# The chunked scan of a state-space mixer, rebuilt: exponents from 32-row matmuls, masks multiplied in pairs, the two directions' states stepped apart

## The chip, the cores and the metric

The kernel runs on all 8 cores of one Trainium2 chip. Every core runs the same program on its own 1280 tokens (cores 0 and 1: one latent sequence of 1024 tokens and one context sequence of 256; cores 2 to 7: five context sequences of 256). No core talks to another. The metric is the device time of the slowest core in microseconds (us). In the text PE is TensorE, ACT ScalarE, DVE VectorE, POOL GpSimd, and SP the engine that only issues transfers.

## The reference, cut to what matters

The model has four layers; layers 0 and 2 mix tokens with a bidirectional state-space scan (SSD), layers 1 and 3 with a Fourier mixer, and an MLP follows each. The change is in the SSD layers alone. What is computed there, for each direction, in chunks of 128 tokens, 4 groups of 8 heads:

```python
dA = dtc * A
cs = jnp.cumsum(dA, axis=2)
seg = cs[:, :, :, None] - cs[:, :, None, :]
decay = jnp.exp(jnp.where(mask, seg, -jnp.inf))           # 128 x 128 per head and chunk
CB = jnp.einsum("bclgn,bcsgn->bclsg", Cc, Bc)
y_diag = jnp.einsum("bclsg,bclsgr,bcsgr,bcsgrp->bclgrp", CB, decay, dtc, xc)
states = jnp.einsum("bclgn,bclgr,bclgrp->bcgrpn", Bc, decay_to_end * dtc, xc)
# h = h * chunk_decay + states, chunk after chunk; h_starts is h before each chunk
y_off = jnp.einsum("bclgn,bcgrpn,bclgr->bclgrp", Cc, h_starts, jnp.exp(cs))
# y = y_f + y_b + d_skip * x, then * SiLU(z), RMSNorm, and the linear map w_out
```

## The kernel before, in words

Each engine has its own instruction list, written out by hand, and the lists meet only in semaphores; an engine works its list strictly in order. An SSD layer runs through these stages:

1. Norm and modulation of the input (`stats`, `modulate`); the small projection for dt; the first six tiles of z (`z(0)` to `z(5)`), each 24 matmuls over 1280 tokens. Beside them ACT and DVE make the tables of dt and of the running sums `cs`.
2. `heads` (L606): the tables `cs` and `negu`, split into a bfloat16 high and low part, are transposed by matmuls against the identity, 20 of them in 6 rounds of one PSUM buffer, each round copied out by DVE (L1243), into `cshlT` and `nuhlT`, in which each of 128 rows is one (part, direction, head).
3. 24 projections with their convolution, and the transposes of x, B and C·B to token-major tiles.
4. The last tiles of z, `z(6)` to `z(15)`. Under the last eight of them the states of head group 0 are made, for both directions, ten chunks each.
5. The main loop of 40 blocks. Block y is head group g = y // 10 and chunk c = y % 10. A block has four units u = 4y + q: direction d = q % 2, half of the group's heads hq = q // 2.
6. The closing norm (`gst`, `gbc`) and the linear map `w_out` in eight output tiles.

One unit of the main loop goes like this. `seg(u)` (PE): the exponents of 4 heads, 512 columns, come from four matmuls of 128 columns (a column of the selection matrix `ecol` broadcast, against `cshlT`), one of 512 columns with `nuhlT`, and one of 512 columns that adds the mask `negm`: six matmuls over all 128 rows. `decay(u)` (ACT, L1063) takes exp out of PSUM into LT, 128x512. `mix(u)` (DVE, through the helper at L1126) multiplies by C·B into MT. `y_within(u)` (PE) is four matmuls of 128 columns with 64-column weights, written to two halves of the PSUM partitions. There are two PSUM banks for the exponents, so `seg(u)` waits for `decay(u - 2)`.

Beside the units a block has: `y_open` (PE), four matmuls that put d_skip·x, made by POOL (L395), into the block's PSUM tile; `y_before(y + 1, d)` (PE), one 512-column matmul of C with the state before the chunk, into the one bank `OB`, and `scale_before` (DVE), which takes it out of OB; `y_close` (PE), eight matmuls of 128 columns that add these; `gate` (DVE). The second use of OB waits for the first one's `scale_before`.

In blocks 0 to 29 the states of the next head group are made, one chunk per direction per block. One step of a state is: `state_start` (ACT, L844) copies the running state out of PSUM to one of 24 slots `hst`; every second step `state_keep` (ACT) copies it for the output too; `state_decay` (DVE) multiplies it in PSUM by the chunk's decay; `weigh` (POOL, L367) makes the weighted x; `state_add` (PE) adds a 512-column matmul. The order on each engine in block y is:

- PE: q=0: seg(4y+2), y_open, y_within(4y), y_before(y+1,0); q=1: seg(4y+3), y_within(4y+1); q=2: seg(4y+4), y_within(4y+2), state_add(d=1), y_before(y+1,1); q=3: seg(4y+5), y_within(4y+3), state_add(d=0), y_close.
- ACT: decay(4y+2), state d=1, decay(4y+3), state d=0, decay(4y+4), decay(4y+5), the squares for the norm in three blocks of ten.
- DVE: mix(4y+2), gate(y-1), state_decay(d=1), mix(4y+3), scale_before(y+1,0), state_decay(d=0), mix(4y+4), `weight` (L1337, the norm's weights on the finished part of the group, in three blocks of ten), mix(4y+5), scale_before(y+1,1).
- POOL: the skip product of block y, then two `weigh`.
- SP: stores of kept states and loads of initial ones.

All matmuls are recorded at one line, L430, all DVE tensor-tensor operations at L1126, copies of ACT at L844; every tile of SBUF is a view of one tensor named `arena`, and PSUM is `pa` (exponents, block output, OB) and `pm` (the running states, transposes).

## Time and profile before

| what | us |
|---|---|
| median of 3 runs (lowest to highest) | 3024.23 (3022.41 to 3024.75) |
| the profiled execution: its time | 3027.71 |
| the profiled execution: its span on the slowest core (core 7) | 3025.9 |
| spans of the other cores | 3012.7 to 3022.9 |
| busy on core 7: PE / DVE / ACT / POOL | 2539.8 / 1174.6 / 1025.0 / 533.9 |
| granted clock of PE, mean on core 7 | 0.940 |
| main loop of layer 0, of layer 2 | about 287 and 286 |

The span is the time from the first to the last instruction of a core; the time of the run lies 1.8 us above the longest span. The busy time of PE is that of its records, which overlap (a matmul's record runs on while the next one streams), so its share says little of how full PE is; what it waits for says more. The main loops are 19% of the span.

### The profile page before, as it was taken

To read this page: it belongs to the slowest core of one execution; us is meant where nothing else is said; L and a number is where in the kernel's file an instruction comes from. 1 tells how busy PE (TensorE), PEld (TensorE's weight loads), DVE (VectorE), ACT (ScalarE), POOL (GpSimd) and SP (SyncE) were. 2 spreads that over 40 slices of the span, in tenths; PEclk is the share of its full clock that TensorE was granted. 3 is DMA by queue.
4 is the path that set the end of the run, shared out by engine and by line. 5 is a ranking of instruction groups with operands and counts; after the bars stand their busy time and mean duration, and the time that the engine had idled before them with its cause. 6 is when DMAs were issued, how large, how long until landed. Compare 5 with 4: busy or idle time off the path is not lost.

```text
span 3025.9 us, 45262 instructions; the slowest of 8 cores (3012.7 to 3025.9 us)
## 1 busy us (share of the span) xinstructions
PE 2539.8 (84%) x17006; PEld 1345.0 (44%) x17006; DVE 1174.6 (39%) x1624; ACT 1025.0 (34%) x1307; POOL 533.9 (18%) x542
## 2 busy tenths in 40 slices
PE   0588788887799969899977888888989996979996
PEld 0344444444355524355534444444435552435553
DVE  0366288842332131332123645887333212133202
ACT  0556455530421041522033655655142103142201
POOL 1001444301112100011200015442002210001110
PEclk9799899998799989899988998999989998989998
DMA  9234421107699940299952435111339994025562
GB/s 176 33 49 52 67 71 65 54 25 92 70 115 118 100 93 1 28 117 116 145 78 35 46 52 86 61 54 40 53 49 113 117 100 98 1 28 63 59 60 77
DMA packets 415664, 215.90 MB, mean 71 GB/s; under 512 B 189792, under 2 KB 395744, under 8 KB 415456
## 3 DMA queue, kind: packets, MB, share of 16 engines
q0 software_dynamic: 391840, 151.28, 45.7%
q1 hardware_dynamic: 23616, 61.74, 6.0%
q8 instruction: 144, 2.36, 0.3%
q14 instruction: 64, 0.52, 0.1%
HBM read 332.78 MB, written 31.46 MB: 120 GB/s over the span
## 4 chain that ended last, share of the span: by engine, by line
PE 70%; ACT 10%; issue 8%; DVE 8%; DMA 4%; DVEq 0%; ACTq 0%; POOL 0%; POOLq 0%; SPq 0%
PE pa L430 65%; PE pm L430 5%; DVE arena L1126 4%; DVE arena L1123 2%; DMA arena<-ada_w 2%; ACT arena L865 2%; ACT arena L854 2%; ACT arena L984 2%; ACT arena L1063 1%; DMA arena<-ssd_w_out 1%; DVE arena L1182 1%; ACT arena L844 1%; ACT arena L859 0%; ACT arena L857 0%; DVE arena L1337 0%
## 5 line engine op out<-in xcount | busy, mean ns | idle before, releaser
L430 PE MATMUL pa<-arena 128*128 128x512 bf16 (+3 forms) x14426 | 2385.7, 324 | 226.1 <-DVE arena L1126 93.0
L430 PEld LDWEIGHTS pa<-arena 128*128 128x128 bf16 (+1 forms) x14426 | 1230.6, 100 | 1320.8 <-issue 484.1
L1126 DVE TENSOR_TENSOR arena<-arena 128x512 bf16<-128x512 bf16 (+5 forms) x568 | 419.9, 748 | 533.6 <-ACT arena L888 391.3
L430 PE MATMUL pm<-arena 128*128 128x2 bf16 (+3 forms) x2580 | 239.3, 216 | 236.1 <-DMA arena<-ada_w 71.2
L1123 DVE SCALAR_TENSOR_TENSOR arena<-pa,arena 128x1279 f32<-128x1279 f32 (+2 forms) x160 | 202.4, 1282 | 593.6 <-PE pa L430 505.0
L854 ACT ACTIVATE arena<-arena 128x1280 bf16<-128x1280 f32 x72 | 86.9, 1262 | 803.0 <-PE pa L430 799.2
L888 ACT ACTIVATE arena<-pa 128x1280 f32<-128x1280 f32 x128 | 158.4, 1237 | 412.2 <-PE pa L430 412.2
L430 PEld LDWEIGHTS pm<-arena 128*128 128x128 bf16 x2580 | 130.7, 100 | 335.8 <-issue 299.6
L1063 ACT ACTIVATE arena<-pa 128x512 bf16<-128x512 f32 x320 | 190.8, 598 | 249.5 <-PE pa L430 239.1
L1126 DVE TENSOR_TENSOR arena<-pa,arena 128x512 bf16<-128x512 f32 (+2 forms) x304 | 196.0, 645 | 145.9 <-PE pa L430 145.3
L844 ACT ACTIVATE arena<-pm 128x512 bf16<-128x512 f32 (+2 forms) x370 | 210.1, 595 | 125.0 <-PE pm L430 124.8
L1123 DVE SCALAR_TENSOR_TENSOR arena<-arena 128x256 f32<-128x256 f32 (+3 forms) x210 | 173.9, 878 | 173.3 <-ACT arena L859 107.4
L343 POOL DMA_DIRECT2D arena<-mlp_w x128 | 129.6, 1013 | 565.1 <-PE pa L430 523.7
L343 POOL DMA_DIRECT2D arena<-ada_w x96 | 84.2, 880 | 820.4 <-PE pm L430 608.5
L367 POOL TENSOR_TENSOR arena<-arena 128x512 bf16<-128x512 bf16 x160 | 168.1, 1057 | 298.8 <-PE pm L430 283.5
L1126 DVE TENSOR_TENSOR pm<-pm,arena 128x512 f32<-128x512 f32 x160 | 110.0, 691 | 67.6 <-ACT arena L844 67.1
L343 POOL DMA_DIRECT2D arena<-ssd_w_in x50 | 43.7, 874 | 461.5 <-PE pa L430 381.1
L865 ACT ACTIVATE arena<-arena 128x1024 bf16<-128x1024 f32 (+1 forms) x128 | 99.0, 821 | 24.1 <-DVE arena L1123 22.7
L395 POOL TENSOR_TENSOR arena<-arena 128x512 bf16<-128x512 bf16 x80 | 84.1, 1051 | 117.0 <-PE pa L430 117.0
L971 ACT ACTIVATE arena<-pa,arena 128x1280 f32<-128x1280 f32 x48 | 68.1, 1418 | 58.1 <-PE pa L430 58.1
L984 ACT ACTIVATE arena<-arena 128x1280 bf16<-128x1280 f32 x48 | 60.5, 1261 | 5.6 <-DVE arena L1126 5.6
L945 ACT ACTIVATE arena<-pa 128x1280 bf16<-128x1280 f32 x32 | 39.1, 1235 | 66.5 <-PE pa L430 66.4
(36 smaller groups left out, 285.4 us busy)
## 6 DMA issues: line engine op xcount, KB each, us to landing
arena<-mlp_w POOLq DMA_DIRECT2D x128, 512.0 KB, 8.9
arena<-ada_w POOLq DMA_DIRECT2D x96, 512.0 KB, 7.9
st_out<-arena SPq DMA_DIRECT2D x80, 256.0 KB, 2.0
arena<-ssd_w_in POOLq DMA_DIRECT2D x32, 512.0 KB, 6.2
arena<-xT SPq DMA_DIRECT2D x16, 640.0 KB, 7.7
arena<-ssd_w_out POOLq DMA_DIRECT2D x16, 512.0 KB, 11.9
arena<-dftA SPq DMA_DIRECT2D x16, 512.0 KB, 6.8
x_spill<-arena SPq DMA_DIRECT2D x8, 640.0 KB, 7.8
```

What stands on the lines that cost most here:

```text
L343: pool.dma_start(out=dst, in_=src.rearrange("(k p) n -> p k n", p=128)).then_inc(S[w], tick(w, by=16))
L367: pool.tensor_tensor(out=h8(xwt[d][k % 2]), in0=h8(x_tm[g][:, c, :]), in1=perhead(wst, d, c, g), op=ALU.mult).then_inc(S["xw"], tick("xw", ...
L395: pool.tensor_tensor(out=h8(xD[y % 2]), in0=h8(x_tm[g][:, k, :]), in1=d_bc[:, g * 8:(g + 1) * 8].unsqueeze(2).to_broadcast([128, 8, 64]), ...
L430: return pe.matmul(out, lhsT, rhs, start=start, stop=stop, skip_group_check=True)
L844: return act.activation(out=out, in_=in_, func=AF.Copy)
L854: act.activation(out=sqb[k % 2], in_=src[:, k, :], func=AF.Square).then_inc(S["sq"], tick("sq", q, k))
L865: ins = act.activation(out=hT[:, k, r0:r1], in_=tmpf[k % 2][:, r0:r1], func=AF.Identity, bias=mb[:, b_off + k, u:u + 1])
L888: act.activation(out=rt[ft % 2], in_=PA[ft % 2][:, 0:T], func=AF.Relu).then_inc(S["rt"], tick("rt", i, ft))
L984: act.activation(out=out, in_=cvb[t % 2], func=AF.Silu).then_inc(S["cvs"], tick("cvs", j, t))
L1063: act.activation(out=LT[u % 2], in_=SEG[u % 2], func=AF.Exp).then_inc(S["lt"], tick("lt", j, u))
L1123: return dve.scalar_tensor_tensor(out=out, in0=in0, scalar=scalar, in1=in1, op0=op0, op1=op1)
L1126: return dve.tensor_tensor(out=out, in0=in0, in1=in1, op=op)
```

## The change

What it does, part by part:

- **Exponents.** The tables are staged so that each head group and each (head half, direction) has 32 rows of its own: a table `segL[g]` (128 rows, 1280 columns) and `segR[g]` (128 rows, 512 columns). The exponents of 4 heads are then one matmul over 32 rows and 512 columns, and the mask one over 128 rows. Units go in pairs v = 2y + hq: `seg(v)` issues the 32-row matmul of direction 0 and of direction 1, side by side, each to its own bank, then the two masks.
- **LT and MT** are now 128x1024, two each. ACT still takes exp in two instructions of 512; DVE's `mix(v)` is one instruction of 1024 that waits for both.
- **Skip term.** Instead of a product for each block, POOL makes a diagonal 128x1024 once per group (`skip_diagonal`), and `y_within(v)` has twelve matmuls with 64-column weights (for each of 4 heads: the diagonal, direction 0, direction 1, all three on the same half of the partitions); `y_open` goes.
- **States.** Direction 1 is still ten steps ahead (step y + 10 in block y); direction 0 is only two ahead (step y + 2 in block y, up to y = 37). Steps at which the state starts from zero by the layout of the sequences skip the start copy, the decay and the block's `y_before`; steps that start from an initial state scale the loaded tile directly. Slots `hst`: 13 instead of 24.
- **Order in a block.** All four lists are rewritten (below).
- **Transposes of the tables** (`head_rows`) move from a stage of their own between the weights' k-steps of `z(4)` and `z(5)`: 56 matmuls in 16 rounds over two PSUM buffers, copied out by ACT and DVE in turn. DVE clears the staging tiles first (2 large and 14 small memsets).
- **Norm's weights**: out of the loop, 16 instructions of 1280 columns behind it; the first output tile of `w_out` waits for them one by one, and `gbc` (the broadcast of the norm) moves behind that first tile.

The core of the diff:

```diff
+                def seg(v):
+                    y, hq = v // 2, v % 2
                     g, c = y // 10, y % 10
...
-                    for hh in range(4):
-                        mm(out[:, hh * 128:(hh + 1) * 128], ecol[:, jj0 + hh:jj0 + hh + 1].to_broadcast([128, 128]),
-                           cshlT[:, ck], hh == 0, False)
-                    mm(out.rearrange("p (h l) -> p h l", h=4), nuhlT[:, ck],
-                       ecol[:, jj0:jj0 + 4].unsqueeze(2).to_broadcast([128, 4, 128]), False, False)
-                    mm(out, ident, negm[d], False, True).then_inc(S["seg"], tick("seg", j, u))
...
+                    for d in range(2):
+                        rows32 = slice(32 * (2 * hq + d), 32 * (2 * hq + d) + 32)
+                        if v:
+                            pe.wait_ge(S["lt"], at("lt", j, 2 * v - 2 + d))
...
+                        mm(SEG[d], segL[g][rows32, c * 128:(c + 1) * 128], segR[g][rows32, :], True, False)
+                    for d in range(2):
+                        mm(SEG[d], ident, negm[d], False, True).then_inc(S["seg"], tick("seg", j, 2 * v + d))
...
+                    pe.wait_ge(S["mt"], at("mt", j, v))
                     for hh in range(4):
...
+                        mm(out, xh, diagD[g % 2][:, hl, :], hl < 2, False)
+                        for d in range(2):
+                            ins = mm(out, xh, MT[v % 2][:, d * 512 + hh * 128:d * 512 + (hh + 1) * 128], False, False)
+                    ins.then_inc(S["ydone"], tick("ydone", j, v))
```

The new loop on PE, ACT and DVE:

```diff
                 for y in range(40):
+                    seg(2 * y + 1)
+                    y_within(2 * y)
+                    if y < 39:
+                        y_before(y + 1, 0)
+                    if y < 30:
+                        state_add(1, y + 10)
+                    if y < 39:
+                        seg(2 * y + 2)
+                    y_within(2 * y + 1)
+                    if y >= 2:
+                        gated_squares(y - 2)
+                    if y < 39:
+                        y_before(y + 1, 1)
+                    if y < 38:
+                        state_add(0, y + 2)
+                    y_close(y)
...
                 for y in range(40):
+                    decay(4 * y + 2)
+                    decay(4 * y + 3)
+                    if y <= 30:
+                        state_keep(1, y + 9)
+                    if y < 30:
+                        state_start(1, y + 10)
+                    if y < 39:
+                        decay(4 * y + 4)
+                        decay(4 * y + 5)
+                        state_keep(0, y + 1)
+                    if y < 38:
+                        state_start(0, y + 2)
+                    if y:
+                        gated_squares(y - 1)
...
                 for y in range(40):
+                    mix(2 * y + 1)
+                    if y < 30:
+                        state_decay(1, y + 10)
+                    if y:
+                        gate(y - 1)
+                    if y < 39:
+                        scale_before(y + 1, 0)
+                        mix(2 * y + 2)
+                    if y < 38:
+                        state_decay(0, y + 2)
+                    if y < 39:
+                        scale_before(y + 1, 1)
```

What a state step waits for, and the new places of the transposes and of the broadcast:

```diff
+                def state_add(d, n):
+                    pe.wait_ge(S["xw"], at("xw", j, d, n))
+                    if not fresh(d, n):
+                        pe.wait_ge(S["kc"], at("kc", j, d, n))
+                    elif n:
+                        pe.wait_ge(S["ho"], at("ho", j, d, n - 1))
...
-                z(4)
-                z(5)
+                z(4, head_rows)
+                z(5, lambda ki: head_rows(8 + ki))
...
+                    linear(ot % 2, wv, 0, 16, 0, ygT, True, True, ("yn", j) if ot == 0 else None).then_inc(
+                        S["wo"], tick("wo", j, ot))
                     release(n, "wo", j, ot)
+                    if ot == 0:
+                        pe.wait_ge(S["gst"], at("gst", j))
+                        for b, (r0, r1) in enumerate(RANGES):
```

## Rows read from the trace of the kernel before

**Rows 1.** Busy time by stage: start:end, length, each engine's busy time, PEclk, DMA.
```profile
350.00:366.00 16.00, 11.33 (x56) 5.55 (x54) 4.96 (x8) 6.88 (x11) 11.19 (x11) 0.85 0.41 77
366.00:653.00 287.00, 235.69 (x2231) 129.33 (x2230) 221.35 (x376) 158.42 (x279) 104.08 (x99) 0.97 0.23 56
...
1847.00:2133.00 286.00, 235.99 (x2245) 129.92 (x2244) 220.67 (x376) 159.59 (x281) 104.42 (x100) 0.97 0.23 56
```
**Rows 2.** Waits between 375 and 640 us: who waited for whom, total, times, longest.
```profile
ACT arena L1063 <- PE pa L430: 109.9, 107, 2.1
...
DVE arena L1126 <- ACT arena L1063: 52.0, 71, 2.0
...
PE pa L430 <- DVE arena L1126: 40.3, 60, 2.2
```
**Rows 3.** Timeline around one block (block 6): start, us, engine, what, idle before.
```profile
426.71 2.26 PE L430 MATMUL pa<-arena 128*128 128x512 bf16 x21 [0.66 <-DVE arena L1126]
...
427.89 0.60 ACT L1063 ACTIVATE arena<-pa 128x512 bf16<-128x512 f32 x1 [1.06 <-PE pa L430]
428.39 0.59 ACT L844 ACTIVATE arena<-pm 128x512 bf16<-128x512 f32 x1
428.66 0.43 DVE L1126 TENSOR_TENSOR arena<-arena 128x512 bf16<-128x512 bf16 x1 [0.17 <-ACT arena L1063]
...
429.01 0.68 DVE L1126 TENSOR_TENSOR arena<-pa,arena 128x512 bf16<-128x512 f32 x1
...
429.61 0.69 DVE L1126 TENSOR_TENSOR pm<-pm,arena 128x512 f32<-128x512 f32 x1
...
429.84 1.26 PE L430 MATMUL pa<-arena 128*128 128x512 bf16 x11 [0.54 <-DVE arena L1126]
...
431.57 1.04 POOL L367 TENSOR_TENSOR arena<-arena 128x512 bf16<-128x512 bf16 x1 [1.09 <-PE pm L430]
431.79 1.10 DVE L1126 TENSOR_TENSOR arena<-arena 128x512 bf16<-128x512 bf16 x1 [1.02 <-ACT arena L1063]
```
**Rows 4.** PE's timeline cut to single matmuls of that block.
```profile
427.15 0.59 PE L430 MATMUL pa<-arena 128*128 128x512 bf16 x2
...
427.67 0.30 PE L430 MATMUL pa<-arena 128*64 128x128 bf16 x4
...
431.26 0.22 PE L430 MATMUL pa<-arena 128*128 128x128 bf16 x1
431.26 0.39 PE L430 MATMUL pa<-arena 128*128 128x128 bf16 x4
```
**Rows 5.** Groups by shape (xcount | busy us, mean ns): whole span, then 375 to 594.9 us, then a stage.
```profile
L1126 DVE TENSOR_TENSOR arena<-arena 128x640 f32<-128x640 f32 x10 | 7.9, 822 | 3.2 <-ACT arena L954 1.9 <-ACT arena L950 1.0 <-DVE arena L1221 0.3
L1126 DVE TENSOR_TENSOR arena<-arena 128x320 bf16<-128x320 f32 x8 | 3.5, 488 | 0.3 <-DVE arena L1126 0.3
...
L1063 ACT ACTIVATE arena<-pa 128x512 bf16<-128x512 f32 x119 | 71.2, 598 | 89.1 <-PE pa L430 88.9
...
594.90:656.80 61.90, 52.37 (x538) 29.86 (x535) 38.84 (x80) 27.94 (x46) 8.34 (x8) 1.00 0.10 32
```
**Rows 6.** Stage rows as in rows 1, for what PE did before its clock fell or held.
```profile
446.50:449.90 3.40, 1.80 (x17) 0.97 (x16) 3.40 (x7) 2.17 (x4) 1.30 (x2) 1.00 0.34 125
490.90:494.30 3.40, 1.21 (x15) 0.62 (x11) 3.40 (x7) 1.41 (x3) 1.05 (x1) 1.00 0.20 77
494.30:497.70 3.40, 3.40 (x21) 1.70 (x20) 2.42 (x5) 2.17 (x4) 0.73 (x1) 0.50 0.21 80
774.20:777.60 3.40, 1.37 (x8) 0.45 (x6) 2.92 (x3) 3.04 (x3) 0.88 (x1) 1.00 0.57 60
```
**Rows 7.** Timeline of the way into the loop of layer 0.
```profile
361.95 0.59 PE L430 MATMUL pm<-arena 128*128 128x512 bf16 x1 [0.72 <-DVE pm L1126]
...
367.30 1.08 ACT L1063 ACTIVATE arena<-pa 128x512 bf16<-128x512 f32 x2
...
380.80 1.72 PE L430 MATMUL pa<-arena 128*128 128x128 bf16 x22
```
**Rows 8.** Timeline of the table transposes and of the tables' start.
```profile
110.59 0.89 DVE L1126 TENSOR_TENSOR arena<-pm,arena 128x512 f32<-128x512 f32 x2 [6.16 <-PE pm L430]
...
152.26 0.39 PE L430 MATMUL pm<-arena 128*128 128x128 bf16 x4
...
158.95 10.90 PE L430 MATMUL pa<-arena 128*128 128x512 bf16 x48
```
**Rows 9.** Timeline behind the loop of layer 0.
```profile
655.72 1.14 DVE L1337 TENSOR_SCALAR arena<-arena 128x512 bf16<-128x512 bf16 x4
...
656.94 0.69 DVE L1126 TENSOR_TENSOR arena<-pa,arena 128x512 bf16<-128x512 f32 x1
...
661.22 2.08 PE L430 MATMUL pm<-arena 32*128 32x512 f32 x4 [1.56 <-ACT arena L1105]
...
665.21 44.99 PE L430 MATMUL pa<-arena 128*128 128x512 bf16 x240
```

More of the change, by code:

```diff
@@ new lines, in store @@
+                def store(d, n):
+                    if n % 2:
+                        g, c, sto = n // 10, chunk_of(d, n), "st_h%d" % d
+                        sp.wait_ge(S["ho"], at("ho", j, d, n))
+                        sp.dma_start(out=st_d[c // 2, j, d][:, g * 512:(g + 1) * 512], in_=H[d]).then_inc(
+                            S[sto], tick(sto, j, n, by=16))
+                load(0, 0)
+                load(1, 0)
+                for n in range(9):
+                    store(1, n)
+                    if n == 3:
+                        load(1, 1)
@@ L296, in states @@
+                load(0, 1)
+                for y in range(40):
+                    if y <= 30:
+                        store(1, y + 9)
+                    if y < 39:
+                        store(0, y + 1)
+                    if y % 10 == 3 and y < 20:
+                        load(1, y // 10 + 2)
+                    if y % 10 == 9 and y < 20:
+                        load(0, y // 10 + 2)
+                    if y % 10 == 9:
+                        gy = y // 10
                         sp.wait_ge(S["Y"], at("Y", j, 10 * gy + 9))
@@ L578, in ssd, with z @@
                 zw = [0, None]
-                def z(zt):
+                def z(zt, between=None):
                     if zt % 2 == 0:
@@ L726, in y_open @@
[L726 to L741 removed]
+                state_open()
@@ L959, in ssd @@
                     for d in range(2):
-                        ins = copy(dv[:, 0, d], src[:, d])
+                        ins = copy(staged(w, d, 0), by_quarter(src, d))
                     ins.then_inc(S["taba"], tick("taba", j, "h%d" % w))
-                for zt in range(2, 6):
-                    sz(zt)
+                sz(2)
+                sz(3)
+                for u in range(0, 8, 2):
+                    head_rows(u)
+                sz(4)
+                for u in range(8, 16, 2):
+                    head_rows(u)
+                sz(5)
                 def conv_open(t):
@@ L1048, in state_start @@
                         act.wait_ge(S["tr"], at("tr", j, 71))
-                    copy(hst[slot], src).then_inc(S["hbf"], tick("hbf", j, g, d, c))
-                for k in range(NCH):
-                    for d in (1, 0):
-                        if k:
-                            state_keep(0, k - 1, d)
-                        state_start(0, k, d)
-                    if k < 8:
-                        sz(8 + k)
+                    copy(hst[slot], Hin[d] if loaded(d, n) else HB[d]).then_inc(S["hbf"], tick("hbf", j, d, n))
@@ L1291, in ssd @@
                 tm(23)
-                def state_decay(g, k, d):
-                    c = chunk_of(d, k)
-                    dve.wait_ge(S["hbf"], at("hbf", j, g, d, c))
-                    if k and kept(d, k - 1):
-                        dve.wait_ge(S["ho"], at("ho", j, g, d, chunk_of(d, k - 1)))
-                    tt(h8(HB[d]), h8(HB[d]), perhead(kcd, d, c, g), ALU.mult).then_inc(S["kc"], tick("kc", j, g, d, c))
-                for k in range(NCH):
-                    for d in (1, 0):
-                        state_decay(0, k, d)
@@ new lines, in ssd, with mix @@
+                for n in range(NCH):
+                    state_decay(1, n)
+                    if n >= 8:
+                        state_decay(0, n - 8)
+                def mix(v):
+                    g, c = v // 20, v // 2 % 10
+                    dve.wait_ge(S["lt"], at("lt", j, 2 * v + 1))
+                    if v >= 2:
+                        dve.wait_ge(S["ydone"], at("ydone", j, v - 2))
+                    tt(MT[v % 2].rearrange("p (h l) -> p h l", h=8), LT[v % 2].rearrange("p (h l) -> p h l", h=8),
+                       CBT[g][:, c, :].unsqueeze(1).to_broadcast([128, 8, 128]), ALU.mult).then_inc(
+                           S["mt"], tick("mt", j, v))
@@ L1422, in _consts @@
     cbm[:, CB_NEGM + 512:CB_NEGM + 1024] = np.tile(nb, (1, 4))
-    for jj in range(64):
-        cbm[jj, CB_ECOL + jj] = 1.0
-        cbm[64 + jj, CB_ECOL + jj] = 1.0
     d = np.arange(256)
```

499 lines of the change are left out of this document (224 added, 275 removed).

## The prediction, made before the changed kernel ran

> **What bounds the kernel now.** I read the stage table first: the two main loops take 287 and 286 us, and in them PE's records are busy 236 us, DVE's 221, ACT's 158 and POOL's 104 [rows 1]. None is full, so the order of the waits decides. Second, the waits: ACT waits for PE 110 us, DVE for ACT 52, and PE for DVE 40 [rows 2]. That is a ring, PE to ACT to DVE to PE, and not an engine at its limit.
>
> Third, the ring itself in the timeline [rows 3]. At 426.71 PE starts the `y_before` that DVE released; behind it stands a `seg`, whose last matmul starts 0.65 later (0.21 for `y_before`, four of 128 columns at 0.055, one of 512 at 0.21) [rows 3, 4]. Its record runs 0.38, ACT starts 0.15 later (427.89), exp takes 0.60, DVE starts 0.17 later (428.66), the mix 0.43 with the next start 0.34 on (429.01), `scale_before` 0.68, and PE starts 0.15 later. Sum 0.65 + 0.38 + 0.15 + 0.60 + 0.17 + 0.34 + 0.68 + 0.15 = 3.12; the row at 429.84 says 3.13. The second half of the block has the same ring, but its mix takes 1.10 instead of 0.43: it stands behind POOL's product (431.57 to 432.61) [rows 3]. So 3.13 + 0.67 = 3.80, and a block takes 6.93. Over blocks 1 to 29 some are longer: 119 exps in 219.9 us, four a block, make 7.39 a block; the last ten take 61.9, or 6.2 [rows 5]. From the first block's close to the last's I count 29 x 7.36 + 61.9 = 275 us.
>
> **The new ring.** The order decides. In block y PE issues seg(2y+1) and, after y_within(2y) and y_before, must wait in `state_add` of direction 1 before it can issue seg(2y+2). That add waits for `state_decay`, which DVE has behind mix(2y+1), which waits for both exps of seg(2y+1). So from one pair of exponents to the next all runs in line, with nothing of the next pair in flight. The second half is the same with direction 0, and `y_close` stands behind its add as well. Before, `seg` was two units ahead of `y_within`, and both adds and y_close lay in the shadow of the ring. Link by link:
>
> - 32-row pair, then the switch back to 128 rows: no row shows a 32-row bfloat16 matmul. Bounds: the two side by side 0.215 (one 512-column matmul's step, 0.59 - 0.38 [rows 4]), one after the other 0.43. I take 0.215, by the nearest row: 64-column weights on two halves of the partitions, four matmuls in 0.30, two and two side by side, where single ones of 128 columns would need 0.22 + 3 x 0.055 = 0.39 [rows 4]. The switch: after a 512-column matmul at 427.36 (427.15 + 0.21) the next would start at 427.58 but starts at 427.67, 0.09 late [rows 4]; I take 0.095 each way. Together 0.31.
> - first mask 0.38, to ACT 0.15; first exp's step 0.50 (427.89 to 428.39), second exp 0.60; to DVE 0.17 [rows 3].
> - mix of 1024 elements: not in the trace. Bounds 0.43 (as for 512) and 0.86 (twice). A DVE operation takes 488 ns at 320 elements and 822 at 640, so some 150 ns are fixed [rows 5]; 0.15 + 2 x 0.28 = 0.71, next start 0.62 on.
> - decay 0.69, to PE 0.15, add 0.215, switch 0.095 [rows 3, 4].
>
> Sum: 0.31 + 0.38 + 0.15 + 0.50 + 0.60 + 0.17 + 0.62 + 0.69 + 0.15 + 0.215 + 0.095 = 3.88 for the first half; the second has the eight matmuls of y_close more, 0.44: 4.32. A block: 8.20, against 6.93. In blocks with an even number ACT also keeps a state before it starts the next, 0.50 more ahead of the decay, of which 0.37 comes out (the start copy ends 2.92 into the half, the decay could have begun 2.72 in, and 0.17 to DVE); the steps that start from zero need no decay and save 1.0; loaded ones neither. The rest is hidden: PE has some 1.6 us spare in each half, which covers the twelve matmuls of y_within (0.8, even with no two side by side), y_before and the squares' matmuls; DVE's gate and scale_before (0.6 each) lie behind the decay, ACT's squares behind the start copy. POOL starts `weigh` when an add ends and is through 1.2 us into the next half, while the mix starts 2.1 us in: the 0.67 of contention goes, already so in the sum.
>
> Blocks 1 to 29: 29 x 8.20 = 237.8, 18 halves x 0.37 = 6.7, six starts from zero -6, and block 0 had one of these: 239. Blocks 30 to 37 have no add of direction 1: the first half is bound by the exponents' banks (0.31 + 0.38 + 0.15 + 0.50 + 0.60 + 0.15 = 2.1), 2.1 + 4.32 = 6.4, with the same corrections 51; blocks 38 and 39 take 9. Sum 299, so **+24 us per loop**.
>
> **PE's clock.** The loop now runs at a granted clock of 0.97 to 1.00 [rows 1, 5]. In one stretch PE was busy 1.80 of 3.40 us and kept 2.4 GHz; at 490.90 (1.21) and 774.20 (1.37) it went to 1.2 GHz in the next, and a stretch fully busy brought it back [rows 6]. In the new ring PE streams less than half the time in the halves with a kept state, so such falls come often. At 1.2 GHz a 512-column record is 0.59 instead of 0.38 [rows 7], so a half costs 0.21 more for the pair, 0.21 for the mask, 0.21 for the add, every second one 0.44 for y_close: 0.85 on 4.1. With a fifth of the loop's 299 us at the lower level: 299 x 0.2 x 0.21 / 1.21 = 10, **+10**; bounds 0 and the whole loop.
>
> **Outside the ring.**
> - Way in: from the first exp (367.30) to the first y_close (380.80) 13.5 us [rows 7], with contended mixes and states opened and kept in between. Now: bank wait 1.24, a half from zero 2.9, 3.9 to the second add and 0.2: 8.3, and 1.5 for the low clock there. **-4**; bounds 0 and -5.
> - Table transposes: the stage from 152.26 to 158.95 goes, 6.7 us; 56 matmuls x 0.055 = 3.1 come between z's matmuls, with copies of 0.7 behind each pair of k-steps of 0.56: **-3**, 0 if the copies pace them. DVE's memsets (7168 elements in the two large ones, at one element a nanosecond by the slope of rows 5, 7 us, and 1.5 to 2.5 for 14 small ones) fall into the 6.16 us in which DVE waits ahead of dt [rows 8], with PE's z(0) and z(1) behind it: 0, at most 3 late.
> - Tail: from the last gate (656.94) to `w_out` 8.3 us [rows 9]. Now the first weight (0.5 to 0.7 after the gate's 0.69) releases the first output tile 1.5 in, and `gbc`, 4.0 (661.22 to 665.21), stands behind that tile: **-3**. The 16 multiplies of 1280 step by at most 2.5 x 0.285 = 0.71 [rows 9], against PE's k-step of 44.99 / 80 = 0.56: up to 2.4 lost.
>
> Sum per layer 24 + 10 - 4 - 3 - 3 = +24, for two layers **+48**. On the execution's own 3027.7 (span 3025.9 and 1.8 around it) that is 3076; it stood 3.5 above the median, so for the median 3024.2 + 48 = **3072 us**.
>
> At the 32-row matmuls two rules bear on the sum. The Trainium skill, TensorEngine Tiling (Array Packing), Key Properties, says that a change of tiling mode drains the engine, which speaks against a pair between full-array matmuls; the 0.09 above is that, and 0.19 a pair would be the price by it. The Trainium skill, TensorE: Matmul & The Clock Gate, Part 3, says that matmuls on distinct row groups run side by side; no row here shows it, and by it the pair costs what I took.
>
> **The rivals.**
> - *Faster: PE's work is the bound.* A block's columns fall from 11776 to 10240; if the loop follows them, 275 x 0.87 = 239, -36, and with the -10 outside, two layers make -92: 2932. For: PE has the highest busy share [rows 1]. Against: PE waits for DVE in every half block [rows 3], and the new order puts more behind that wait. It decides if PE still finds its next exponents issued ahead of the decay's wait. Chance 0.12.
> - *The pair runs one after the other*, each on the whole array: 0.215 more in each half whose banks are both free, 68 of them: +15 per layer, 3102. For: the only row of matmuls side by side has them on column halves, not on row groups [rows 4]. Chance 0.18.
> - *The clock stays at 1.2 GHz through most of the loop*, because PE's 32-row matmuls and gaps do not bring it back: 38 blocks x 1.8 = 68 instead of 10 per layer: 3188. For: the fall after 1.37 busy of 3.40 [rows 6]. Against: at the lower level PE's own work, some 9 us in a block of 10, is nearly without gaps, which brought it back at 494. Chance 0.10.
> - *What comes back outside equals the loop's loss* (memsets free, way in -5, a mix of 0.5): within 0.2%. Chance 0.03.
>
> The forecast has 0.57. A difference of 0.2%, 6 us, is about what a measurement can tell from none. Faster 0.12, same 0.03, slower 0.85. The range, 3030 to 3195, takes in the serial pair and the low clock, and at its lower end a mix of 0.43 (-0.28 a half, -21 a layer); it leaves out the faster case and some 0.05 above.
>
> **What would show it.** A block of the new loop should take 8.2 (8.6 to 9 with kept states) to block 29, 6.4 to 6.8 after; in the timeline each `state_add` should be the matmul that PE waits for, on DVE, with a pair of exponents right behind; the two 32-row records should start within some ns of each other and the mix read 0.7; POOL should be clear of the mixes; the granted clock of the loop should be near 0.9; `w_out` should start 1.5 us behind the last gate. The prediction is wrong if PE's waits for DVE shrink, or if a block is under 7.

## The result and the profile after

| | before | after |
|---|---|---|
| median, us (lowest to highest; 4 runs each on one chip) | 3024.49 (3022.41 to 3026.97) | 3136.22 (3129.76 to 3400.33) |
| ratio after / before, 95% interval | | 1.0362 (1.0339 to 1.0385) |
| profiled span, slowest core | 3025.9 (core 7) | 3137.9 (core 5) |
| main loop of layer 0, of layer 2, first `y_close` to last | 275.4, 272.9 | 337.3, 332.1 |

The kernel became slower by 112 us (110 by the ratio), not by 48; the time lies inside the range. In some executions of every kernel one die ran at a lower granted clock and the run was longer (the 3400.33 is one); ratios are made without them.

The page of after: its head, the granted clock in 40 slices, and the two groups that now hold the loop.

```profile
span 3137.9 us, 42300 instructions; the slowest of 8 cores (3112.4 to 3137.9 us)
...
PEclk9799767787699989999998995768889998999998
...
L475 PE MATMUL pm<-arena 128*128 128x2 bf16 (+3 forms) x2640 | 257.3, 219 | 391.5 <-DVE pm L1160 181.8
L1097 ACT ACTIVATE arena<-pa 128x512 bf16<-128x512 f32 x320 | 173.9, 595 | 381.8 <-PE pa L475 370.7
```

PE waits 182 us in the span for DVE ahead of a matmul into `pm`, the running states; ACT waits 371 us for the exponents. The clock's row has a hollow under each loop, at 5 to 8. The waits of layer 0's loop, the successors of [rows 2]:

```profile
POOL arena L403 <- PE pm L475: 199.3, 54, 8.6
ACT arena L1097 <- PE pa L475: 144.0, 55, 4.0
DVE arena L1160 <- ACT arena L1097: 130.1, 55, 3.8
...
PE pm L475 <- DVE pm L1160: 71.4, 45, 2.2
```

ACT waited 110 us here before, DVE 52, PE 40. PE's wait is now for `pm`, so it is `state_add` waiting for `state_decay`, no longer `y_before` waiting for OB. Every engine waits longer, once in each half block: the sign of one ring with nothing else in flight. The stage rows of core 5 (start:end, length, busy PE, PEld, DVE, ACT, POOL, clock, DMA), the first of the kernel before, cover the loops from the first `y_close` to the last; [rows 1] begin with the first exp, on core 7:

```profile
378.00:654.00 276.00, 229.13 (x2207) 126.67 (x2205) 216.01 (x373) 153.35 (x270) 96.86 (x92) 0.99 0.21 52
...
370.00:707.00 337.00, 243.03 (x1702) 100.95 (x1700) 155.92 (x244) 147.95 (x270) 70.14 (x65) 0.71 0.15 45
1915.00:2248.00 333.00, 237.74 (x1709) 99.50 (x1706) 155.91 (x245) 147.95 (x270) 71.13 (x66) 0.73 0.14 45
...
385.00:640.00 255.00, 180.79 (x1216) 74.21 (x1214) 115.42 (x181) 111.03 (x203) 60.00 (x57) 0.68 0.13 43
```

DVE has 60 us less work than before (156 against 216) and the loop takes 62 more. The clock was 0.99 and is 0.71 and 0.73. Only two levels occur in these loops, so a loop at 0.71 has spent 58% of its time at 1.2 GHz. Two half blocks in the timeline, at 2.4 GHz, answer [rows 3]:

```profile
507.16 0.38 PE L475 MATMUL pm<-arena 128*128 128x512 bf16 x1 [1.10 <-DVE pm L1160]
507.47 0.09 PEld L475 LDWEIGHTS pa<-arena 32*128 32x128 bf16 x2 [0.24 <-issue]
507.47 2.68 PE L475 MATMUL pa<-arena 32*128 32x512 bf16 x21
507.69 1.04 POOL L403 TENSOR_TENSOR arena<-arena 128x512 bf16<-128x512 bf16 x1 [4.12 <-PE pm L475]
507.79 0.11 PEld L475 LDWEIGHTS pa<-arena 128*128 128x128 bf16 x2 [0.23 <-issue]
508.32 1.00 PEld L475 LDWEIGHTS pa<-arena 128*64 128x64 bf16 x16 [0.42 <-issue]
508.33 1.08 ACT L1097 ACTIVATE arena<-pa 128x512 bf16<-128x512 f32 x2 [2.30 <-PE pa L475]
...
509.59 0.69 DVE L1160 TENSOR_TENSOR arena<-arena 128x1024 bf16<-128x1024 bf16 x1 [1.39 <-ACT arena L1097]
...
510.20 0.69 DVE L1160 TENSOR_TENSOR pm<-pm,arena 128x512 f32<-128x512 f32 x1
...
511.03 0.38 PE L475 MATMUL pm<-arena 128*128 128x512 bf16 x1 [0.89 <-DVE pm L1160]
...
515.73 0.38 PE L475 MATMUL pm<-arena 128*128 128x512 bf16 x1 [2.23 <-DVE pm L1160]
```

The ring, link by link: add at 507.16, pair at 507.47, masks at 507.79, exps 508.33 to 509.41, mix 509.59, decay 510.20, next add 511.03. The 3.87 us agree with the 3.88 worked out, and the second half, with a kept state, takes 4.70 against 4.32 + 0.37. One half earlier, at the lower clock, the adds stand at 501.79 and 507.16:

```profile
499.30:506.00 6.70, 4.67 (x27) 1.95 (x26) 2.27 (x4) 4.90 (x9) 1.04 (x1) 0.50 0.11 42
...
501.79 0.59 PE L475 MATMUL pm<-arena 128*128 128x512 bf16 x1 [2.02 <-DVE pm L1160]
```

This is a second half, with `y_close` and without a kept state, for which 4.32 were worked out at 2.4 GHz: 5.37 is 1.05 more. So the links of the ring were known to a hundredth, and the size was missed at the clock.

### The profile page after: what moved, and what is told of

It is laid out like the page before. It is cut to its first block, busy times and chain, and to the rows that moved or that the text cites. A ratio compares the mean times of both kernels' runs of the same rounds, so it can differ in the third digit from the quotient of the medians.

```text
span 3137.9 us, 42300 instructions; the slowest of 8 cores (3112.4 to 3137.9 us)
## 1 busy us (share of the span) xinstructions
PE 2567.2 (82%) x16026; PEld 1292.4 (41%) x16026; DVE 1073.6 (34%) x1404; ACT 1008.3 (32%) x1291; POOL 464.3 (15%) x470
## 4 chain that ended last, share of the span: by engine, by line
PE 68%; ACT 12%; issue 8%; DVE 8%; DMA 3%; ACTq 1%; DVEq 0%; POOL 0%; POOLq 0%; SPq 0%
PE pa L475 63%; PE pm L475 6%; DVE pm L1160 3%; ACT arena L1097 3%; DVE arena L1157 3%; ACT arena L880 2%; DMA arena<-ada_w 2%; ACT arena L890 2%; ACT arena L901 2%; ACT arena L1029 2%; DVE arena L1160 1%; DMA arena<-ssd_w_out 1%; DVE arena L1216 1%; ACT arena L895 0%; ACT arena L893 0%
## 5 line engine op out<-in xcount | busy, mean ns | idle before, releaser
L475 PE MATMUL pa<-arena 128*128 128x512 bf16 (+2 forms) x13386 | 2404.1, 347 | 154.0 <-ACT arena L901 38.5
L475 PEld LDWEIGHTS pa<-arena 128*128 128x128 bf16 (+2 forms) x13386 | 1168.3, 106 | 1291.9 <-issue 529.1
L1160 DVE TENSOR_TENSOR arena<-arena 128x1024 bf16<-128x1024 bf16 (+4 forms) x408 | 336.4, 840 | 761.6 <-ACT arena L924 392.8
L475 PE MATMUL pm<-arena 128*128 128x2 bf16 (+3 forms) x2640 | 257.3, 219 | 391.5 <-DVE pm L1160 181.8
L475 PEld LDWEIGHTS pm<-arena 128*128 128x128 bf16 x2640 | 136.7, 100 | 528.0 <-issue 499.4
L1097 ACT ACTIVATE arena<-pa 128x512 bf16<-128x512 f32 x320 | 173.9, 595 | 381.8 <-PE pa L475 370.7
L880 ACT ACTIVATE arena<-pm 128x512 bf16<-128x512 f32 (+3 forms) x370 | 212.9, 594 | 142.7 <-PE pm L475 142.6
L403 POOL TENSOR_TENSOR arena<-arena 128x512 bf16<-128x512 bf16 x160 | 167.1, 1048 | 580.9 <-PE pm L475 566.0
L1160 DVE TENSOR_TENSOR arena<-pa,arena 128x512 bf16<-128x512 f32 (+2 forms) x288 | 179.7, 643 | 152.3 <-PE pa L475 137.1
L1160 DVE TENSOR_TENSOR pm<-pm,arena 128x512 f32<-128x512 f32 x128 | 88.8, 695 | 75.6 <-ACT arena L880 75.4
L1219 DVE CAST arena<-pa 128x1280 bf16<-128x1280 f32 x8 | 11.9, 1492 | 111.9 <-PE pa L475 111.9
```

The source lines that it names most:

```text
L403: pool.tensor_tensor(out=h8(xwt[d][n % 2]), in0=h8(x_tm[g][:, c, :]), in1=perhead(wst, d, c, g), op=ALU.mult).then_inc(S["xw"], tick("xw", ...
L475: return pe.matmul(out, lhsT, rhs, start=start, stop=stop, skip_group_check=True)
L880: return act.activation(out=out, in_=in_, func=AF.Copy)
L1097: act.activation(out=LT[v % 2][:, d * 512:(d + 1) * 512], in_=SEG[d], func=AF.Exp).then_inc(S["lt"], tick("lt", j, u))
L1160: return dve.tensor_tensor(out=out, in0=in0, in1=in1, op=op)
```

## The experiments

All times are medians with the ratio to the kernel before on the same chip. The loops are of core 5; the clock is the granted one, each loop's mean from its first `y_close` to its last (before: 0.99, 0.99).

| run | edit | us | ratio (95%) | loops | clock |
|---|---|---|---|---|---|
| after | | 3136.2 | 1.0362 (1.0339 to 1.0385) | 337, 332 | 0.71, 0.73 |
| e1 | 4 matmuls of zeros in PE's wait | 3061.6 | 1.0115 (1.0096 to 1.0133) | 303, 302 | 0.98, 0.98 |
| e10 | 2 of them | 3082.4 | 1.0176 (1.0151 to 1.0202) | 313, 309 | 0.91, 0.91 |
| e11 | 4 of them, 32 rows each | 3185.6 | 1.0518 (1.0488 to 1.0549) | 357, 358 | 0.72, 0.70 |
| e3 | full rows instead of 32 | 3096.6 | 1.0232 (1.0210 to 1.0254) | 320, 322 | 0.86, 0.83 |
| e4 | mask behind each 32-row matmul | 3236.0 | 1.0692 (1.0673 to 1.0711) | 387, 390 | 0.59, 0.59 |
| e8 | e4 and e1 together | 3089.1 | 1.0202 (1.0185 to 1.0219) | 313, 313 | 0.99, 0.99 |
| e5 | one pair of two ahead of its add | 3031.2 | 1.0014 (1.0004 to 1.0024) | 288, 289 | 0.80, 0.78 |
| e2 | both pairs ahead | 2895.6 | 0.9566 (0.9549 to 0.9583) | 221, 219 | 0.98, 0.99 |
| e6 | e2 and e4 | 2926.3 | 0.9659 (0.9634 to 0.9685) | 228, 229 | 0.97, 0.96 |
| e7 | e2 and e3 | 2884 | 0.9531 (0.9512 to 0.9550) | 219, 218 | 0.99, 0.99 |
| e9 | e2, POOL clear of the mixes | 2876.0 | 0.9497 (0.9459 to 0.9535) | 211, 211 | 1.00, 0.99 |

(For e7 the time is the ratio times the 3026.0 of the kernel before on that chip.)

**The clock or the ring? (e1, e10)** PE gets work that needs nothing, in the wait ahead of each add:

```diff
+                def idle_work(n):
+                    for _ in range(n):
+                        mm(PQ, zeros_b, cb[:, 0:512], False, False)
...
                     if y < 30:
+                        idle_work(4)
                         state_add(1, y + 10)
...
                     if y < 38:
+                        idle_work(4)
                         state_add(0, y + 2)
```

> The changed kernel with four 512-column matmuls of zeros, added into the PSUM bank of the squares (they change no value), ahead of each state_add in the main loop: 68 places a layer, 4 x 0.215 = 0.86 us in PE's wait of some 1.6 us. Theory 1 (the loop's extra time beyond the ring is PE's clock at 1.2 GHz in its waits): the granted clock of the loops rises from 0.70 to over 0.95, a half block reads 3.9 and 4.3 (4.7 with a kept state) throughout, each loop takes about 300 instead of 335 us, and the run some 3136 - 70 = 3065 us. Rival (the clock is not what lengthens the loop, the matmuls that release it are late for another reason): the added work costs or changes nothing, 3136 to 3200 us.

Measured 3061.6. The stage rows of core 5:

```profile
380.00:600.00 220.00, 170.12 (x1385) 72.38 (x1384) 112.42 (x176) 107.86 (x198) 59.72 (x55) 0.99 0.14 50
1900.00:2150.00 250.00, 198.23 (x1646) 85.02 (x1644) 129.80 (x204) 123.81 (x227) 58.10 (x55) 1.00 0.14 51
```

With the clock back the loops take 303 and 302 us, against the 299 of the prediction's sum of links; PE does more and the kernel is 75 us faster. So of the loops' growth 28 and 29 us (303.1 against 275.4, 302.0 against 272.9) are the ring and 34 and 30 the clock. With two matmuls instead of four:

> The changed kernel with two matmuls of zeros of 512 columns ahead of each state_add instead of four. The ring's links at 2.4 GHz are unchanged, so between the two known ends, 3136 us with none (loops at 0.67 to 0.71 of full clock) and 3062 with four (0.99 to 1.00). Theory: the clock follows PE's share of the time in its wait: loop clock near 0.85, loops near 317, 3095 us (3070 to 3120). Rival 1: two are as good as four: 3062 to 3070, clock 0.97 or more. Rival 2: two do nothing for the clock: 3125 or more.

It came to 3082.4, between the two ends and nearer to the full filling, with the loop's clock at 0.91 where 0.85 was expected. The clock follows by degrees, and 0.91 costs 10 and 7 us a loop.

**Does the form of the matmuls count? (e3, e4, e8, e11)** In e3 both 32-row matmuls are replaced by 128-row ones of identity and mask; the exponents are left out of the sum.

```diff
-                        mm(SEG[d], segL[g][rows32, c * 128:(c + 1) * 128], segR[g][rows32, :], True, False)
+                        mm(SEG[d], ident, negm[d], True, False)
```

> The changed kernel with the two 32-row matmuls of a pair replaced by two of 128 rows (the identity against the mask once more; the exponents themselves are left out). They cannot stand side by side (+0.215 us a half) but need no switch there (-0.19), so at the same clock the ring is the same within 0.03 us. Theory A (the low clock comes from the waits alone): granted clock of the loops stays near 0.70 and the run near 3136 us. Theory B (the 32-row matmuls do less to hold the clock than full ones): the clock rises, to 0.85 or more, and the run takes 3070 to 3100 us.

It ran at 3096.6, 40 us under the changed kernel. Core 5's loops hold 28 of that (320 and 322 against 337 and 332), which is about what their clock gives, 0.86 and 0.83 against 0.71 and 0.73: by the prediction's price 18 and 11 (an estimate). The rows of the first loop of e3 and, below it, of e4:

```profile
368.00:688.00 320.00, 212.77 (x1709) 102.54 (x1710) 156.44 (x245) 147.94 (x270) 71.19 (x66) 0.86 0.17 49
...
370.00:757.00 387.00, 313.48 (x1707) 120.53 (x1706) 156.58 (x245) 156.06 (x270) 71.17 (x66) 0.59 0.13 39
```

But e3 changes two things at once: the rows, and PE's streaming time with 128 rows, which grows by two 512-column matmuls a half. That is as much as e10's two matmuls of zeros add, and they brought 0.91. So e3 alone does not say whether the 32-row matmuls hold the clock less or the full ones simply add to it; e11 below does. In e4 the second `for d in range(2):` of `seg` goes, so that each mask stands directly behind its own 32-row matmul:

```diff
                         mm(SEG[d], segL[g][rows32, c * 128:(c + 1) * 128], segR[g][rows32, :], True, False)
-                    for d in range(2):
                         mm(SEG[d], ident, negm[d], False, True).then_inc(S["seg"], tick("seg", j, 2 * v + d))
```

> The changed kernel with each mask directly behind its own 32-row matmul (32 rows, mask, 32 rows, mask). The pair no longer stands side by side and there are two more switches a pair. Ring at 2.4 GHz: the second mask ends at 0.31 + 0.215 + 0.095 + 0.215 + 0.095 + 0.38 = 1.31 and its exp can start at 1.46 instead of 1.34, so +0.12 a half, 150 halves in both layers: +18 us, 3154. If the grouping is worth more than that (the first mask also late, or the clock lower), 3170 and up; if it is worth nothing, 3136.

It ran at 3236.0: 100 us more, not 18. The clock fell to 0.59; why a mask in between lowers it was not separated from the pair's standing one after the other. To see whether the shape changes themselves or the clock cost this, e8 adds e1's filling:

> Closed ring as in the changed kernel, each mask directly behind its own 32-row matmul, and four matmuls of zeros with 512 columns ahead of each state_add, in PE's wait. Theory 1 (the 100 us that the mask between cost were PE's clock): the granted clock of the loop comes back to 0.97 or more, and by durations at 2.4 GHz the second exp starts 0.12 us later in a half block (1.555 against 1.435 after the pair's start): 78 x 0.12 = 9 us a loop, 3062 + 18 = 3080 us, loops near 312. Rival 2 (the changes of shape cost much more than 0.1 us each and are in line): loops 330 or more with the clock at 1: 3115 or more. Rival 3 (more changes of shape hold the clock down whatever PE does in its wait): loop clock under 0.85, 3180 or more.

3089.1, and loops of 313, with the clock at 0.99 (forecast 3080 and 312): for the most part the clock. Against e1, 27 of the 100 us are left. Its timeline (core 7) gives the plain price of a mask in between:

```profile
471.42 0.09 PEld L475 LDWEIGHTS pa<-arena 32*128 32x128 bf16 x1 [0.24 <-issue]
...
471.73 0.10 PEld L475 LDWEIGHTS pa<-arena 128*128 128x128 bf16 x1 [0.23 <-issue]
...
472.06 0.09 PEld L475 LDWEIGHTS pa<-arena 32*128 32x128 bf16 x1 [0.23 <-issue]
...
472.37 0.10 PEld L475 LDWEIGHTS pa<-arena 128*128 128x128 bf16 x1 [0.23 <-issue]
472.69 1.22 PEld L475 LDWEIGHTS pa<-arena 128*64 128x64 bf16 x17 [0.23 <-issue]
```

Each weight load stands 0.31 to 0.33 behind the last, 1.27 us for the four; in the changed kernel pair and masks take 0.85 (507.47 to 508.32). The difference of 0.42 fits the 0.215 of a second pass and two more shape changes of 0.10. The Trainium skill, TensorEngine Tiling (Array Packing), Key Properties, says that changing the tiling mode drains the engine; this trace agrees, with about 0.10 us a change. In the closed ring without filling the same edit made the loops 49 and 58 us longer. The cleanest test of the form is e11: e1's filling, but with 32 rows.

```diff
-                        mm(PQ, zeros_b, cb[:, 0:512], False, False)
+                        mm(PQ, zeros_b[0:32, :], cb[0:32, 0:512], False, False)
```

> As the kernel with four matmuls of zeros of 512 columns ahead of each state_add, but these four have 32 rows each (32-row weights of 128 columns) instead of 128, on the same row group, so that they follow one another and take as many of PE's cycles. Theory A (what PE does in its wait counts for the granted clock by time alone, whatever its rows): loops at 0.97 or more, 3062 to 3072 us as with 128 rows; a change of shape in each wait is hidden. Theory B (32-row matmuls hold the clock less than full ones, which e3 and e4 point to): the loop's clock stays at 0.85 or below, loops 315 or more, 3090 us or more; if they count as nothing, 0.7 and 3130.

```profile
380.00:600.00 220.00, 203.28 (x1149) 72.82 (x1149) 94.37 (x147) 88.07 (x162) 49.55 (x46) 0.68 0.13 44
1900.00:2150.00 250.00, 229.71 (x1237) 80.50 (x1237) 104.05 (x162) 97.88 (x180) 65.29 (x60) 0.65 0.24 54
...
L475 PE MATMUL pa<-arena 32*128 32x512 bf16 x303 | 99.5, 500 | 0.0
```

These are core 5's. PE's records cover 203 of 220 us, more than in e1 (170), and yet the clock stays at 0.68 and 0.65; over the whole loops it is 0.72 and 0.70, as without any filling (0.71 and 0.73). The same columns over 128 rows had brought these stretches to 0.99 and 1.00. Theory B holds, at its far end: as far as the clock shows, the 32-row matmuls count as nothing. Their own time at 1.2 GHz lengthens the ring, and the run ends at 3185.6. The Trainium skill, TensorE: Matmul & The Clock Gate, Part 1, says that the throttled state is the default and that activity releases it; here PE was active and stayed throttled, so the measurement decides that not all activity releases it.

**Opening the ring (e5, e2, e6, e7, e9).** e2 moves each pair ahead of the add:

```diff
+                seg(1)
                 for y in range(40):
-                    seg(2 * y + 1)
                     y_within(2 * y)
                     if y < 39:
                         y_before(y + 1, 0)
+                        seg(2 * y + 2)
                     if y < 30:
                         state_add(1, y + 10)
-                    if y < 39:
-                        seg(2 * y + 2)
...
                         y_before(y + 1, 1)
+                        seg(2 * y + 3)
                     if y < 38:
                         state_add(0, y + 2)
```

> The changed kernel with PE's list alone reordered: in each half block the next pair of exponents is issued ahead of the state_add (seg(1) ahead of the loop, seg(2y+2) before the add of direction 1, seg(2y+3) before the add of direction 0). Theory (the ring through mix, decay and state_add is what the order made): a half is then bound by the exponents' banks, 2.1 us, or by PE's own work, 2.6 us, a block by 5.2 to 6.2 us, a loop by 210 to 250 us, the run 2900 to 2980 us, faster than the kernel before. Rival 1 (the ring is not made by the order, since the state chain of each direction is itself as long): no faster than 3100. Rival 2 (PE's clock stays low): 3000 to 3060.

2895.6, just under the range: the ring is gone, and the kernel beats both. Its waits in the loop (375 to 535 us) and its largest DVE group:

```profile
ACT arena L1097 <- PE pa L475: 43.4, 36, 3.5
...
PE pm L475 <- DVE pm L1160: 21.4, 42, 0.8
DVE arena L1160 <- ACT arena L1097: 19.1, 20, 2.6
...
L1160 DVE TENSOR_TENSOR arena<-arena 128x1024 bf16<-128x1024 bf16 x56 | 55.6, 993 | 26.2 <-ACT arena L1097 19.1 <-PE pa L475 6.4
```

e5 moves only `seg(2 * y + 2)`:

```diff
+                    if y < 39:
+                        seg(2 * y + 2)
                     if y < 30:
                         state_add(1, y + 10)
-                    if y < 39:
-                        seg(2 * y + 2)
```

> The changed kernel with only the even-numbered pairs moved: seg(2y+2) issued ahead of direction 1's state_add, seg(2y+1) left behind direction 0's. Theory (the ring): the half whose pair is still behind its add keeps its 3.9 us to the decay; in the other the next exponents are already under way when the add waits, and DVE's own row decides (gate 0.6, scale_before 0.68, mix 0.62, decay 0.69), so that a block at 2.4 GHz takes some 7.0 us instead of 8.2 and a loop 264; with the granted clock of the loop up to about 0.85 because PE waits less, about 275, against 335 in the changed kernel: 3136 - 2 x 60 = 3016 us (2990 to 3045). Rival 1: both halves are one ring and the first opening frees it all: near 2895 as with both pairs moved. Rival 2: a single closed half keeps PE's clock down (0.7), and most of the gain fails: 3070 or more.

3031.2, within its range, with loops of 288 and 289 for the 275 expected, since the clock came to 0.80 and 0.78 and not to 0.85. One closed half of two still costs 67 and 70 us a loop against e2, and this kernel merely equals the one before. e6 and e7 repeat e4 and e3 in the open ring:

> Both pairs moved ahead of the adds, and each mask directly behind its own 32-row matmul instead of behind the pair. It adds two changes of tile shape a pair (0.19 us) and sets the two 32-row matmuls one after the other (0.215): 0.4 us of PE's time in each half block. Theory (with the ring open PE has slack and its clock stays up): PE's busy share goes from 0.82 to about 0.9 of the loop, the exponents come 0.1 to 0.4 late in halves that wait for DVE anyway: 2895 + 15 = 2910 us (2895 to 2935), loop clock 0.95 or more. Rival: the mask between the 32-row matmuls brings the clock down here too, as it did with the ring closed: loop clock under 0.85, 2960 us or more.

> Both pairs moved ahead of the adds, and the 32-row matmuls replaced by 128-row ones of identity and mask; the exponents themselves are left out of the sum, so that the output differs. Theory B (in the closed ring the full-row form gained 40 us by the granted clock alone): with the ring open the clock is at 0.98 anyway, and two 128-row matmuls one after the other cost what the pair and its two changes of shape cost (0.43 against 0.405): within 10 us of 2895. Rival A (the full-row form is faster in itself, by changes of shape that cost more than 0.1): 2875 or less.

2926 and 2884, +31 and −12 us against e2, where in the closed ring the same edits made +100 and −40. PE has little to wait for and the clock stays up. e6's loops are 8 and 10 us longer than e2's and its two ways in 2.7 each, about the plain price; e7's loops are only 2 and 1 us shorter, so most of its 12 lie outside the loops and say nothing of the form. e9 looks for the next bound: a mix of 1024 takes 0.69 alone (509.59 above), but 0.99 on average in e2, where it starts while POOL's product runs.

```diff
                     if y < 30:
+                        if y >= 2:
+                            pool.wait_ge(S["mt"], at("mt", j, 2 * y - 2))
                         weigh(1, y + 10)
                     if y < 38:
+                        if y >= 2:
+                            pool.wait_ge(S["mt"], at("mt", j, 2 * y - 1))
                         weigh(0, y + 2)
```

> Both pairs moved ahead of the adds, and in addition POOL's product for a state two blocks on waits until the next mix is through, instead of starting with the end of the add. In the version with the pairs moved, 56 mixes take 993 ns on average where one alone takes 0.69, and DVE is busy 131 of 160 us. Theory: DVE's row with the mix beside POOL's product paces the half blocks: 0.30 less a mix, 60 of them in blocks with products, 18 us a loop and 36 in all: 2859 us (2850 to 2875), mixes at about 700 ns. Rival 1: PE (131 of 160) or ACT's step takes over after the first tenths: 2880 to 2895. Rival 2: the product now comes late for the add: 2900 or more.

```profile
L1164 DVE TENSOR_TENSOR arena<-arena 128x1024 bf16<-128x1024 bf16 x57 | 41.4, 726 | 31.2 <-ACT arena L1101 21.0 <-PE pa L479 10.1
...
POOL arena L403 <- DVE arena L1164: 94.4, 55, 5.6
...
PE pm L479 <- DVE pm L1164: 19.2, 34, 0.8
```

(All from 375 to 535 us; L1164, L1101 and L479 are L1160, L1097 and L475 of the others.) The mixes fell to 0.73, near what was expected, and the run to 2876.0, 5.0% under the kernel before: a gain of 20 us of the 36 forecast, 1 us outside its range. DVE's idle time ahead of the mixes grew from 26 to 31 us as their busy time fell by 14: part of what it saved it waits for now, a third of that wait on PE. Which link of the open ring came next wasn't tried.

## Why the prediction was right or wrong, step by step

- **The ring and its place: right.** `state_add` is the matmul that PE waits for, on DVE, with a pair of exponents 0.31 behind. 3.87 and 4.70 measured against 3.88 and 4.69. At the restored clock the loop is 303 and 302 against 299.
- **PE's clock: this step failed.** The term was "a fifth of the loop's 299 us at the lower level", +10. The loops ran at 0.71 and 0.73, so 58 and 54% of the time at 1.2 GHz, and against e1 that cost 34 and 30. The price per share was near (299 x 0.58 x 0.21 / 1.21 = 30); the share was nearly three times too small. It was read from what PE did in stretches of the old loop [rows 6], where every matmul has 128 rows, and carried to a loop in which the pair has 32: by e11 such matmuls did not help to hold the clock. Where PE also had full rows in the pair's place (e3) the share was 28 and 34%, so with them too a fifth would have been short. The third rival had the mechanism and the words for it ("because PE's 32-row matmuls and gaps do not bring it back") at a chance of 0.10 and 68 us a layer; the measured 34 and 30 lie about halfway, since the level falls and comes back in turn. The argument against it, that PE's work at the lower level is nearly without gaps, fails in the timeline: from 499.30 to 506.00 the clock is at 0.50, and PE waits 2.02 us ahead of the add at 501.79.
- **Pair side by side, 0.215, and the switch, 0.095: right.** One pair's weights load within 0.09 us, the masks stand 0.32 behind. The Trainium skill, TensorE: Matmul & The Clock Gate, Part 3, has matmuls on distinct row groups run side by side, and the trace agrees. The rival of one after the other falls.
- **Mix of 1024, 0.71: right**, 0.69, and POOL is clear of it (product 507.69 to 508.73, mix from 509.59).
- **Blocks 30 to 37, 6.4: near.** 55.0 and 53.8 us for eight, 6.9 and 6.7, at a clock still under 1.
- **Way in, −4: too much.** From the first exp's end to the first `y_close` 13.4 and 13.8 became 12.4 and 12.4. The timeline shows what was left out:

```profile
355.32 1.28 ACT L1097 ACT_TABLE_LOAD   x1 [3.60 <-PE pa L475]
...
357.80 1.19 DVE L1160 TENSOR_TENSOR arena<-arena 128x1024 bf16<-128x1024 bf16 x1 [5.28 <-ACT arena L1097]
...
359.74 3.42 PE L475 MATMUL pa<-arena 128*128 128x512 bf16 x18 [4.13 <-DVE arena L1160]
360.25 0.10 PEld L475 LDWEIGHTS pa<-arena 32*128 32x128 bf16 x2 [0.44 <-issue]
```

  `y_before(0, 1)` stands ahead of `seg(1)` and waits for the bank OB, that is for the `scale_before` behind a mix which runs beside POOL's products (1.19). The second pair starts at 360.25, 2.6 after the banks were free, not 0.15.
- **Table transposes, −3: near, by pieces that the sum did not have.** From the last dt matmul to the end of the first projection 53.5 and 53.8 became 51.3 and 50.9. Two rows of before and two of after, layer 0:

```profile
139.26 10.72 PE L430 MATMUL pa<-arena 128*128 128x512 bf16 x48 [5.55 <-ACT arena L945]
...
156.71 10.53 PE L430 MATMUL pa<-arena 128*128 128x512 bf16 x48
...
140.62 1.23 PE L475 MATMUL pa<-arena 128*128 128x512 bf16 x3 [7.10 <-ACT arena L984]
...
154.15 8.82 PE L475 MATMUL pa<-arena 128*128 128x512 bf16 x48
```

  From `z(4)` to the first projection (156.71, 154.15) the gain is 3.9, in layer 2 3.0, as worked out. But `z(4)` starts 3.5 and 1.9 later behind dt: DVE takes dt up 3.5 us behind its matmuls, after the memsets, where it was 0.2, and 0, at most 3, was counted for that. And 1.7 come back that nobody counted: the first projection began at a clock of 0.50 before, behind the gaps of the old stage, and begins at 1.00 now. That the total is near −3 is luck in part.
- **Tail, −3: too much where the clock falls.** `w_out` starts 2.4 behind the start of the last gate (forecast 1.5) instead of 8.3, but from the last `y_close` to the end of its second tile the gain is only 1.7 and 0.7:

```profile
707.04 0.69 DVE L1160 TENSOR_TENSOR arena<-pa,arena 128x512 bf16<-128x512 f32 x1 [2.75 <-PE pa L475]
707.91 7.49 DVE L1404 TENSOR_SCALAR arena<-arena 128x1280 bf16<-128x1280 bf16 x16 [0.17 <-DVE arena L1160]
...
709.48 5.01 PEld L475 LDWEIGHTS pa<-arena 128*128 128x128 bf16 x29 [0.21 <-issue]
...
719.09 1.34 PE L475 MATMUL pm<-arena 32*128 32x512 f32 x4
...
721.97 12.25 PE L475 MATMUL pa<-arena 128*128 128x512 bf16 x55
```

  The first tile takes 9.6 us for sixteen k-steps, at about 0.6 instead of 0.56, and `gbc` still keeps the second one away for 2.9. On core 7, whose clock reads 1.00 throughout here, the same way takes 22.7 instead of 27.4 us in layer 0; in layer 2, where its clock reads 0.82, 26.2 instead of 26.9. So the rest of the forecast gain hung on the clock.
- **Not in the sum:** from the first projection to the last tile of z −3.0 and −2.0; and in layer 0 on core 5 the last six tiles of `w_out` took 8.5 more. That is the clock of this one execution: from 714 us on cores 4 and 5 were granted 0.81 of the full clock where they streamed, and no other core was. Core 5's row, then core 7's:

```profile
722.00:757.00 35.00, 35.00 (x161) 17.38 (x161) 12.58 (x12) 0.38 (x1) 2.62 (x3) 0.81 0.36 44
...
722.00:757.00 35.00, 34.51 (x247) 19.46 (x245) 13.34 (x14) 0.00 (x0) 4.15 (x5) 1.00 0.41 53
```

  A tile takes 10.5 us at 0.81 and 8.65 at 1.00. In the two executions that followed core 5's span was 3120.0 and 3107.9, against 3137.9 here.

The sum for core 5: layer 0 −2.2 −3.0 −0.7 −1.0 +61.9 −1.7 +8.5 = +61.8, layer 2 −2.9 −2.0 −0.2 −1.4 +59.2 −0.7 = +52.0, together 114 (the −0.7 and −0.2 lie between z and the first exps), and the core's spans differ by 115 (3022.9 and 3137.9). Forecast were 2 x 24. Of the 66 us that are missing, the clock's term holds 44 (24 and 20), the ring's 9 (28 and 29 against 24), the 0.81 in `w_out` 8.5, and the rest are the way in and the tail, less what z gained.

## What to carry to other kernels

In an order written out by hand, look at what an engine must wait for before it may issue the next item of the longest chain: the same instructions took 337 us with the exponents behind the state's add (303 with the clock held by filler) and 221 ahead of it. When PE gets gaps, price its clock as a term of its own, and count as holding it only such work as the trace shows at full clock; a run with filler matmuls in the gaps separates ring and clock in one step. A packed matmul saves PE's cycles, which helps only where PE is the bound; beside gaps, where other PE work would have held the clock, it can cost more than it saves.

## What the runs showed of the hardware

- Four 512-column matmuls a half block held PE at 2.4 GHz with 128 rows (0.99 and 1.00), and did nothing for the clock with 32 rows (0.68 and 0.65, without them 0.67 in the same stretches), though PE's records were busy 92% of the time. Both fillings multiply by zeros. What else of their form counts (the number of row groups at once, the data) wasn't tried.
- A mask between two 32-row matmuls costs 0.42 us a pair at 2.4 GHz, and took the closed loops from 0.71 and 0.73 to 0.59 of full clock, 100 us in all; with the clock held it cost 27 us, and 31 in the open ring.
- Beside 2.4 and 1.2 GHz the rows show 0.81 of the full clock: cores 4 and 5 had it for 106 us in all, in pieces from 714 us on, in the changed kernel's profiled execution, while cores 6 and 7 of the same die did not.
- DVE's multiply of 1024 bfloat16 elements reads 0.69 alone and 0.99 on average where POOL's products start beside it; keeping POOL back gave 0.73. The Trainium skill, SBUF — State Buffer, SBUF: two separate sides, tells of a port pair that the two share as an exclusive lock, and these rows agree.
